# Transposing x unnormalised between the first products and scaling the projections on eviction

## The diff under test

x is loaded in five column blocks, alternating with the first weights. TensorE transposes it as it is, in eight pieces of 256 columns, three ahead of the first product and five between the halves of the first group. norm_w, now one value per partition, is multiplied in when the pieces are split. ScalarE sums the squares of x during the first group; the row factor is put on a diagonal and spread to all partitions by one matmul, and VectorE multiplies it into each of the six groups of every round as it leaves PSUM, where before ScalarE or the consumers read PSUM. The first round stands in code of its own.

```diff
-                sp.dma_start(x_rows[:, t, :], x_tiles[:, t, :]).then_inc(x_in[t], 16)
+            def load_x_cols(n, a, b):
+                sp.dma_start(x_rows[:, :, a:b], x_tiles[:, :, a:b]).then_inc(x_in[n], 16)
             def load_in(unit, rnd):
                 g, j = divmod(unit, G_UNITS)
@@ -182,8 +185,15 @@
                              w_out_rows[:, 2 * j:2 * j + 2, bass.ds(chunk * NC, NC)]
                              ).then_inc(raw_in[j % RAW_SLOTS], 16)
-            for unit in range(RAW_SLOTS):
-                load_in(unit, 0)
+            load_x_cols(0, 0, 256)
+            load_in(0, 0)
+            load_x_cols(1, 256, 512)
+            load_x_cols(2, 512, 1024)
+            load_in(1, 0)
+            load_x_cols(3, 1024, 1536)
+            load_x_cols(4, 1536, 2048)
+            load_in(2, 0)
+            load_in(3, 0)
...
-            for t in range(ST):
-                pe.wait_ge(x_normed, t + 1)
-                if t == 0:
+            def turn_x(q):
+                if q == 0:
                     pe.wait_ge(ident_in, 16)
-                for b in range(2):
-                    if t >= 2:
-                        pe.wait_ge(h_lo_ready, 2 * (t - 2) + b + 1)
-                    bank = 4 * (t % 2) + 2 * b
-                    for i in range(8):
-                        last = nc.tensor.transpose(ps[:, bank + i // 4, (i % 4) * P:(i % 4 + 1) * P],
-                                                   x_rows[:, t, (8 * b + i) * P:(8 * b + i + 1) * P],
-                                                   ident[:, :])
-                    last.then_inc(x_transposed, 1)
+                pe.wait_ge(x_in[q if q < 2 else 1 + q // 2], 16)
+                if q >= 3:
+                    pe.wait_ge(h_lo_ready, q - 3 + 1)
+                bank = 2 + 2 * (q % 3)
+                for kk in range(2):
+                    k = 2 * q + kk
+                    for t in range(ST):
+                        last = nc.tensor.transpose(ps[:, bank + kk, t * P:(t + 1) * P],
+                                                   x_rows[:, t, k * P:(k + 1) * P], ident[:, :])
+                last.then_inc(x_transposed, 1)
...
-            with pe.Fori(0, ROUNDS) as r:
+            def pe_round(r, first=False):
                 for m in range(HALVES):
                     g, hk = divmod(m, G_HALVES)
+                    if first and m == 0:
+                        for q in range(3):
+                            turn_x(q)
+                    if first and 1 <= m <= 5:
+                        turn_x(m + 2)
+                    if first and g == K:
+                        pe.wait_ge(h_lo_ready, hk + 1)
...
-                    if g == K and hk in (0, 4):
-                        pe.wait_ge(h_lo_ready, 2 * ST - (hk == 0))
...
+                    if first and m == 7:
+                        pe.wait_ge(rstd_diag_ready, ST)
+                        pe.wait_ge(ones_set, 1)
+                        nc.tensor.matmul(ps[:, OB, :], ones_f32, rstd_diag, start=True, stop=True).then_inc(rstd_spread, 1)
...
+            pe_round(0, first=True)
+            with pe.Fori(1, ROUNDS) as r:
+                pe_round(r)
...
-            def x_high(t, b):
-                act.wait_ge(x_transposed, 2 * t + b + 1)
-                bank = 4 * (t % 2) + 2 * b
-                nc.scalar.copy(h_hi[:, 8 * b:8 * b + 8, t * P:(t + 1) * P],
-                               ps[:, bank:bank + 2, :].rearrange("p b (k s) -> p (b k) s", s=P)
-                               ).then_inc(h_hi_ready, 1)
+            def x_high(q):
+                act.wait_ge(x_transposed, q + 1)
+                for kk in range(2):
+                    k = 2 * q + kk
+                    nc.scalar.activation(h_hi[:, k, :], ps[:, 2 + 2 * (q % 3) + kk, :], ACT.Copy,
+                                         scale=nw[:, k:k + 1]).then_inc(h_hi_ready, 1)
             def x_stats(t):
-                act.wait_ge(x_in[t], 16)
+                if t:
+                    act.wait_ge(x_squared, t)
                 nc.scalar.activation(at_hi[:, :, :].rearrange("p t n -> p (t n)"), x_rows[:, t, :], ACT.Square,
                                      accum_out=x_ss[:, t:t + 1]).then_inc(x_squared, 1)
-                act.wait_ge(x_squared, t + 1)
-                nc.scalar.activation(x_rms[:, t:t + 1], x_ss[:, t:t + 1], ACT.Sqrt, bias=eps_t[:, :],
-                                     scale=1.0 / D).then_inc(x_rms_ready, 1)
+                if t == ST - 1:
+                    act.wait_ge(x_squared, ST)
+                    nc.scalar.activation(x_rms[:, :], x_ss[:, :], ACT.Sqrt, bias=eps_t[:, :],
+                                         scale=1.0 / D).then_inc(x_rms_ready, 1)
...
-            x_stats(0)
-            x_stats(1)
-            for t in range(ST):
-                x_high(t, 0)
-                if t + 2 < ST:
-                    x_stats(t + 2)
-                x_high(t, 1)
-                if t == ST - 2:
-                    split_high(0, 0)
-                    split_high(1, 0)
-            for h in range(2, W_SLOTS):
-                split_high(h, 0)
-            act.wait_ge(lam_summed, 1)
-            nc.scalar.activation(lam_exp[:, :], lam_sum[:, :], ACT.Exp).then_inc(lam_exped, 1)
+            act.wait_ge(nw_in, 16)
+            for q in range(5):
+                x_high(q)
+                if q >= 1:
+                    split_high(q - 1, 0)
...
+                    if first and m <= 3:
+                        x_high(m + 4)
+                    if first and 2 <= m <= 5:
+                        x_stats(m - 2)
...
                         n = m // 8 - 1
                         if n == 0:
...
-                        act.wait_ge(w_used, r * HALVES + m)
...
-                        squares(wk(3 * n), sq_hi, ps[:, 2 * n:2 * n + 2, :])
+                        if first and n == 0:
+                            act.wait_ge(lam_summed, 1)
+                            nc.scalar.activation(lam_exp[:, :], lam_sum[:, :], ACT.Exp).then_inc(lam_exped, 1)
+                        act.wait_ge(qk_scaled, r * 2 + n + 1)
+                        squares(wk(3 * n), sq_hi, wk(2))
...
-                    if m == 24:
-                        act.wait_ge(w_used, r * HALVES + 24)
-                        act.wait_ge(diff_lo_ready, r + START)
-                        nc.scalar.copy(wk(4), ps[:, 0:2, :]).then_inc(evacuated, 1)
...
                         nc.scalar.preload_act_table(ACT.Silu)
-                        act.wait_ge(w_used, r * HALVES + 32)
-                        act.wait_ge(head_mixed, r * 2 + START)
-                        nc.scalar.activation(gate[:, :, :], ps[:, 2:4, :], ACT.Silu).then_inc(evacuated, 1)
...
                         nc.scalar.copy(wp_hi, wp_raw[:, :]).then_inc(wp_hi_ready, 1)
-                    if m == 40:
-                        act.wait_ge(w_used, r * HALVES + 40)
-                        act.wait_ge(q_low_ready, r * 2 + 2)
-                        nc.scalar.copy(wk(0), ps[:, 0:2, :]).then_inc(evacuated, 1)
...
-                        nc.scalar.activation(wk(0), ps[:, 2:4, :], ACT.Silu).then_inc(evacuated, 1)
+                        act.wait_ge(evacuated, r * 4 + 4 + START)
+                        nc.scalar.activation(wk(0), wk(0), ACT.Silu).then_inc(pool_gate_ready, 1)
                     if last_round and 44 <= m < 48:
...
-            def x_low(t, b):
-                dve.wait_ge(h_hi_ready, 2 * t + b + 1)
-                bank = 4 * (t % 2) + 2 * b
-                nc.vector.tensor_tensor(h_lo[:, 8 * b:8 * b + 8, t * P:(t + 1) * P],
-                                        ps[:, bank:bank + 2, :].rearrange("p b (k s) -> p (b k) s", s=P),
-                                        h_hi[:, 8 * b:8 * b + 8, t * P:(t + 1) * P].bitcast(F32), ALU.subtract
-                                        ).then_inc(h_lo_ready, 1)
-            dve.wait_ge(norm_spread, 1)
-            def x_norm(t):
-                dve.wait_ge(x_rms_ready, t + 1)
-                setup(nc.vector.reciprocal(x_rstd[:, t:t + 1], x_rms[:, t:t + 1]))
-                nc.vector.scalar_tensor_tensor(out=x_rows[:, t, :], in0=x_rows[:, t, :], scalar=x_rstd[:, t:t + 1],
-                                               in1=norm_row, op0=ALU.mult, op1=ALU.mult).then_inc(x_normed, 1)
+            def x_low(q):
+                for kk in range(2):
+                    k = 2 * q + kk
+                    dve.wait_ge(h_hi_ready, k + 1)
+                    ins = nc.vector.scalar_tensor_tensor(
+                        out=h_lo[:, k, :], in0=ps[:, 2 + 2 * (q % 3) + kk, :], scalar=nw[:, k:k + 1],
+                        in1=h_hi[:, k, :].bitcast(F32), op0=ALU.mult, op1=ALU.subtract)
+                ins.then_inc(h_lo_ready, 1)
...
-            x_norm(0)
-            x_norm(1)
...
-                split_low(h, 0)
-            dve.wait_ge(x_normed, ST)
+            dve.wait_ge(nw_in, 16)
+            for q in range(5):
+                x_low(q)
+                if q >= 1:
+                    split_low(q - 1, 0)
```

(151 more changed lines are left out.)

## The computation

```python
h = rms_norm(x, norm_w)                  # x: 512 x 2048; one factor per token, times norm_w
proj = h @ w_in                          # 2048 x 6144
q, k, v, g_a, u_p, g_p = split(proj)     # six groups of 1024 columns
attn = diff_attention(q, k, v, ...)      # q and k: RMS norm per 64-wide head, rope, softmax difference, RMS norm
pool = multiscale_pool(u_p, w_pool, pool_scale)   # four centred window means
mixed = concatenate([attn * silu(g_a), pool * silu(g_p)])
out = x + mixed @ w_out                  # 2048 x 2048
```

## Where the time went without the edit

| what | value |
|---|---|
| median of three runs | 826.01 us (825.94 to 826.08) |
| span of the profiled execution | 824.4 us |
| PE busy | 802.7 us (97%), 3616 instructions |
| PEld busy | 662.8 us (80%) |
| DVE busy | 468.4 us (57%) |
| ACT busy | 364.6 us (44%) |
| chain that ended last | PE 96%, DVE 2%, ACT 1%, DMA 1% |
| PEclk, 40 slices of the span | 98 in the first two, then 9 throughout |

### Its profile

How to read it: one execution, slowest core, us unless ns; L and a number is a source line. 1 busy time by engine, 2 the same in 40 slices (tenths; PEclk the granted TensorE clock), 3 DMA queues, 4 the chain that set the end, 5 groups by cost and what they waited for, 6 DMA issues and landing times.

```text
span 824.4 us, 10257 instructions
## 1 busy us (share of the span) xinstructions
PE 802.7 (97%) x3616; PEld 662.8 (80%) x3616; DVE 468.4 (57%) x694; ACT 364.6 (44%) x590; POOL 2.5 (0%) x5
## 2 busy tenths in 40 slices
PE   3799999999999999999999999999999999999998
PEld 3688888888888888888888888888888888888886
DVE  5628775772686667428775672686668643232322
ACT  6544445542454634454346543454644542222220
POOL 1000000000000000000000000000000000000000
PEclk9899999999999999999999999999999999999999
DMA  9233622213244222233622223254212464424331
GB/s 339 82 103 102 179 77 78 69 59 127 76 127 129 74 76 76 77 101 102 178 76 76 76 70 108 81 144 130 66 63 77 128 204 153 146 88 148 102 102 51
DMA packets 69525, 89.12 MB, mean 108 GB/s; under 512 B 4481, under 2 KB 53889, under 8 KB 68993
## 3 DMA queue, kind: packets, MB, share of 16 engines
q1 hardware_dynamic: 67632, 86.72, 33.8%
q10 hardware_dynamic: 1874, 2.18, 0.9%
HBM read 78.39 MB, written 4.19 MB: 100 GB/s over the span
## 4 chain that ended last, share of the span: by engine, by line
PE 96%; DVE 2%; ACT 1%; DMA 1%; issue 0%; DVEq 0%; ACTq 0%
PE ps L292 94%; PE ps L382 2%; DVE mixed L663 1%; DVE h_lo L653 1%; DMA mixed<-in_x 1%; ACT at_hi L468 0%; PE ps L354 0%; DVE mixed L856 0%; PE ps L284 0%; ACT h_hi L461 0%; ACT x_rms L471 0%; DVE x_rstd L662 0%; DVEq L852 0%; DVEq L661 0%; ACTq L466 0%
## 5 line engine op out<-in xcount | busy, mean ns | idle before, releaser
L669 DVE TENSOR_TENSOR w_lo<-raw,w_hi 128x512 fp32r<-128x512 f32 x256 | 175.5, 690 | 300.4 <-ACT w_hi L483 297.8
L483 ACT CAST w_hi<-raw 128x512 fp32r<-128x512 f32 x256 | 158.7, 622 | 374.0 <-PE ps L292 373.0
L292 PE MATMUL ps<-h_hi,w_hi 128*128 128x512 f32 x768 | 303.0, 395 | 1.8 <-DVE h_lo L653 1.8
L292 PE MATMUL ps<-h_lo,w_hi 128*128 128x512 f32 x768 | 300.4, 391 | 0.0
L292 PE MATMUL ps<-h_hi,w_lo 128*128 128x512 f32 x768 | 205.9, 390 | 0.0
L292 PEld LDWEIGHTS ps<-h_hi,w_hi 128*128 128x128 f32 x768 | 144.8, 189 | 31.8 <-ACT w_hi L483 2.2
L292 PEld LDWEIGHTS ps<-h_hi,w_lo 128*128 128x128 f32 x768 | 144.4, 188 | 30.6
L292 PEld LDWEIGHTS ps<-h_lo,w_hi 128*128 128x128 f32 x768 | 144.9, 189 | 29.6
L292 PE MATMUL ps<-w_hi,h_hi 128*128 128x512 f32 x256 | 99.7, 389 | 0.0
L292 PE MATMUL ps<-w_hi,h_lo 128*128 128x512 f32 x256 | 99.6, 389 | 0.0
L292 PE MATMUL ps<-w_lo,h_hi 128*128 128x512 f32 x256 | 99.6, 389 | 0.0
(11 more groups left out here) (105 smaller groups left out, 584.3 us busy)
## 6 DMA issues: line engine op xcount, KB each, us to landing
raw<-in_w_in SPq DMA_DIRECT2D x96, 512.0 KB, 3.6
raw<-in_w_out SPq DMA_DIRECT2D x32, 512.0 KB, 3.8
mixed<-in_x SPq DMA_DIRECT2D x8, 1024.0 KB, 6.9
out<-mixed SPq DMA_DIRECT2D x3, 1024.0 KB, 6.5
kh_twice<-kh_twice SPq DMA_DIRECT2D x8, 256.0 KB, 5.3
kl_twice<-kl_twice SPq DMA_DIRECT2D x8, 256.0 KB, 6.0
q_stack<-v_hi SPq DMA_DIRECT2D x8, 256.0 KB, 3.6
wp_raw<-in_w_pool ACTq DMA_DIRECT2D x4, 256.0 KB, 3.3
```

The costliest lines, as they stand in the source:

```text
L292: last = nc.tensor.matmul(dst, lhs, rhs, start=first and i == 0, stop=final and i == len(pairs) - 1, skip_group_check=True)
L483: nc.scalar.copy(w_hi[:, h % W_SLOTS, :], raw[:, unit % RAW_SLOTS, part * 512:part * 512 + 512]).then_inc(w_hi_ready, 1)
L669: nc.vector.tensor_tensor(w_lo[:, h % W_SLOTS, :], raw[:, unit % RAW_SLOTS, part * 512:part * 512 + 512], w_hi[:, h % W_SLOTS, :].bitcast( ...
```

## Forecast, written ahead of the run

The prediction took TensorE, running product after product from 28.12 us to the end, to bound the kernel. Its terms: 826 - 19 (opening) + 9.5 (8 for evictions, about 1.5 for the row factor) = 816.5 us, range 809 to 821.5.

## On the chip

Change in run time: +0.25%.

The changed kernel takes 828.07 us (median of 10 runs, 827.38 to 828.59) against 826.03 us; the ratio is 1.0025, with a 95% interval of 1.0016 to 1.0034. It is 2 us slower; 816.5 us were forecast.

A forecast was written before the change was run, and what follows sets the result against it.

The forecast's parts named there:

- The gain of the opening: First group of products: starting on the first columns of x, it ends near 32.5 us, not 51.5; 19 us gained.
- The chain in front of the squares: Scaled eviction ahead of K's and Q's squares: TensorE waits 0.5 and about 1.5 us per round, 8 us over four.
- The other four evictions of a round: Evictions other than those ahead of the squares of K and Q: should fit into idle time.
- The row factor's making: First round: waiting for the row factor adds about 1.5 us.
- The strongest way to slower: All six evictions per round reach TensorE, about 1.2 us each, 29 us against 19 gained: 836 us; slower given 0.03.

## Afterwards

### Why the prediction was wrong

The kernel became 2.0 us slower where 9.5 us were to be gained. The main cause: each round, the eviction that multiplies in the row factor stands in front of the squares of K and of Q, and TensorE waits at the end of that chain. With the same evictions behind the squares (which then lack the row factor) the kernel took 818.09 us in place of 828.07, and with the evictions alone, added to the kernel before, 834.45 in place of 826.03. That eats the opening's gain, which was forecast at twice its size: of the 11.6 us between forecast and measurement, 10.1 lie there.

**The gain of the opening: wrong in size, and this is the step that failed.** The prediction had the first group end near 32.5 us, from the arrival of its last weights behind the loads and ScalarE's four squarings, and so counted 19 us. It took the transfers and ScalarE as the limit and never laid TensorE's own work beside them. The first product starts at 12.81 us, and 96 products at 0.227 us are 21.8 us: the group could not have ended before 34.6 even with no wait. With the opening alone, without evictions and row factor, the kernel took 817.09 us, 8.9 less than before. The changed kernel's trace accounts for the end of the group near 42.2 us: 12.81, plus 21.8 for the products, plus 1.7 since the first half takes 4.4 us and not 2.7 (its first eight products stand 0.43 us apart, as those before did), plus five pieces of x, eight transposes each, of 0.87 to 0.89 us between the halves, 4.4 in all, plus 0.9 of waits for ScalarE's weights, plus some 0.6 that is left, where products start late behind a transpose or a wait. TensorE and ScalarE of the changed kernel in the first group, by their timelines (L301 is a product, L294 a transpose, L351 the matmul that spreads the row factor, L481 the high part of x, L503 that of the weights):

```profile
12.81 0.78 PE L301 MATMUL ps<-h_hi,w_hi 128*128 128x512 f32 x1
...
17.32 1.04 PE L294 MATMUL ps<-ident,mixed 128*128 128x128 f32 x8
18.11 0.47 PE L301 MATMUL ps<-h_hi,w_hi 128*128 128x512 f32 x1
...
41.29 1.07 PE L301 MATMUL ps<-h_hi,w_lo 128*128 128x512 f32 x4
43.44 1.13 PE L351 MATMUL ps<-probs,gate 128*128 128x512 f32 x2 [1.08 <-DVE probs L710]
44.00 0.80 PE L301 MATMUL ps<-h_hi,w_hi 128*128 128x512 f32 x1
...
18.39 1.27 ACT L481 ACTIVATE h_hi<-ps,nw 128x512 fp32r<-128x512 f32 x2 [3.42 <-PE ps L294]
...
38.31 0.61 ACT L503 CAST w_hi<-raw 128x512 fp32r<-128x512 f32 x1
```

ScalarE, taken for the slow one, waited for TensorE: 3.42 us before the copy at 18.39, and it made the high part of the group's last weights at 38.31 us, not 28.5, since its copies follow the transposes between the halves one by one. The transposes hid nothing: before, they ran while TensorE had nothing else to do; between the products each takes TensorE's own time. So the 15.3 us by which the first product comes earlier had shrunk to 9.6 by the end of the group.

**The chain in front of the squares: right.** The prediction read that the low part of the squares was done 0.94 us before TensorE took it, and that at Q the eviction must also queue behind VectorE's addition; it priced the evictions at 0.5 us for K and 1.5 for Q, 8 us over four rounds. The evictions alone, added to the kernel before, cost 8.4 us by the medians (the interval of the ratio spans 7.7 to 10.9), and the changed kernel's second round is 2.2 us longer than before, of which TensorE's two waits are 1.66. The changed kernel, second round, on ScalarE, VectorE and TensorE (L687 is the scaled eviction, L521 the first of ScalarE's two squares, L766 the addition; the PE lines are the sums of the squares, which take VectorE's low part, L736):

```profile
202.77 1.06 ACT L521 ACTIVATE work<-work 128x1024 f32<-128x1024 f32 x1 [2.05 <-DVE work L687]
...
227.15 1.06 ACT L521 ACTIVATE work<-work 128x1024 f32<-128x1024 f32 x1 [4.37 <-DVE work L687]
...
201.51 1.22 DVE L687 TENSOR_TENSOR work<-ps,rstd_row 128x1024 f32<-128x1024 f32 x1 [1.37 <-PE ps L301]
...
224.64 1.22 DVE L766 TENSOR_TENSOR work<-work 128x1024 f32<-128x1024 f32 x1
225.89 1.22 DVE L687 TENSOR_TENSOR work<-ps,rstd_row 128x1024 f32<-128x1024 f32 x1
...
207.28 1.19 PE L301 MATMUL ps<-q_stack,ones_pair_r 128*128 128x512 f32 x4 [0.36 <-DVE q_stack L736]
231.58 1.21 PE L301 MATMUL ps<-q_stack,ones_pair_r 128*128 128x512 f32 x4 [1.30 <-DVE q_stack L736]
```

At K the eviction begins as the group ends, and 1.26 us later the squares. At Q VectorE first finishes K's rope addition, the eviction comes 1.25 us behind the start of that, and TensorE waits 1.30 us. The other four evictions of a round cost next to nothing: with the squares of K and Q moved ahead, a round is as long as before (153.90 and 153.97 us).

**The row factor's making: near.** Forecast at 1.5 us, it measured 2.2 by the medians: without it the kernel took 825.89 us. TensorE stops 1.08 us for the diagonal and loses the rest to the spreading matmul and the slow product behind it; 0.4 of it comes back in a shorter wait at K's squares, so that the traces put the net at 1.8.

**The strongest way to slower** supposed that all six evictions reach TensorE. Only two of six do; the loss came with an opening half as good, not with more waits.

The Trainium skill, in "Perfetto Trace Analysis", section "Identifying the Most-Contended Engine", says that the busy share of matmuls is no good measure of how near a kernel is to its limit. The trace agrees in so far as PE was busy for 802.7 us before, for 805.7 in the slower changed kernel, and again for 802.7 in the run with the squares ahead of the evictions, which took 818.09.

### What to carry to other kernels

When work is moved ahead of or between the products, add up the bounding engine's own work from its new start first; transfers and helpers can only make the end later than that. Before an operation is put in front of a chain that the bounding engine waits for, read how long before that engine's need the chain ended: there were 0.94 us here, and the wait was longer (1.30 us in place of 0.36) where the eviction had to queue behind an addition. A scaling that only later steps need can stand behind the part of the chain that is awaited; that order alone was worth 10 us here. In this kernel the squares do need the row factor as long as q and k carry it. But a norm per head divides out a factor per token, up to the small constant under its root, so K and Q could also stay unscaled and their evictions fall away; that is argued from the formula, and no run shows it.

### What was not expected of the hardware

The prediction took 2.13 us to issue each load of 512 rows, from the kernel before. In the changed kernel the same instruction took 0.52 us when it was the second load, 1.20 as the fifth, and 1.78 each for the last two. The seventh load was issued by 7.4 us, where seven at 2.13 us would have taken until about 15.6. By issue: start, length, queue, line.

```profile
1.25 0.52 SPq L179 DMA_DIRECT2D raw<-in_w_in  x1
...
2.92 1.20 SPq L179 DMA_DIRECT2D raw<-in_w_in  x1
...
7.42 3.55 SPq L179 DMA_DIRECT2D raw<-in_w_in  x2
```

That the length grows with what is queued is read from these rows and was not tried by itself.

The changed kernel's slow first products have no settled cause. In the kernel before, the first eight products stood 0.43 us apart while the granted clock was 0.50 to 0.53 (28 to 32 us), which is the lower of TensorE's two levels, 1.2 GHz; before that TensorE had worked in bursts of transposes with gaps of 1.8 to 2.5 us. In the run with the evictions alone, which has the same opening, they stood 0.23 us apart at a granted clock of 1.00 (28 to 30 us), so this opening can come out either way: the second half of the group began 4.59 us behind the first product in the one profile and 2.85 in the other. In the changed kernel the first eight stood 0.43 us apart, and yet the profile gives a granted clock of 1.00 there (12 to 18 us).
